# The order of gate and up phases in a pair of experts, with a joint gather and single-pass return of the small result

### Which function is being tuned?

```python
def swiglu(h, w_gate, w_up, w_down):
    return (jax.nn.silu(h @ w_gate) * (h @ w_up)) @ w_down

def moe_swiglu(h, w_router, b_router, w_gate, w_up, w_down):
    ...
    top_val, top_idx = lax.top_k(logits, TOP_K)
    gates = jax.nn.softmax(top_val, axis=-1)
    ...
    for e in range(N_EXPERTS):
        y = y + combine[:, e:e + 1].astype(h.dtype) * swiglu(ht, w_gate[e], w_up[e], w_down[e])
```

### What was edited?

Within each tile of a pair the phases now come as large gate, small gate, large up, small up. The chunks asked for ahead of the routing are therefore 0 to 7 and 16 to 23, and those in places used once are 5, 21, 22 and 23. A new chunk takes the ring slot with the earliest chunk. Both experts' tokens of the next pair are gathered by one series of products 192 columns wide instead of one of 128 and one of 64. The small result is split into a high and a low part (ScalarE, then VectorE) and brought back in single-pass products, two per quarter, instead of one float32 product. PSUM banks and waits are dealt out anew.

```diff
+        ys_hi, _ = place(z2, "ys_hi", [P, NT], f32r)
+        ys_lo, _ = place(z2 + NT, "ys_lo", [P, NT], f32r)
...
-        back_s, z2 = place(z2, "back_s", [P, S])
+        back_s, z2 = place(z2, "back_s", [P, S], f32r)
...
         for i in range(3):
-            ONCE[13 + i] = (once[:, i, :], once_r[:, i, :])
...
+            ONCE[21 + i] = (once[:, i, :], once_r[:, i, :])
+
+        RING_FIRST = (0, 1, 2, 3, 6, 7, 16, 17, 18, 19, 4, 20)
+        FIRST = tuple(range(8)) + tuple(range(16, 24))
+        ASKED = FIRST + tuple(n for n in range(PAIRS * PAIR_CHUNKS) if n not in FIRST)
...
+        for n in ASKED[E_FIRST:]:
+            i = holds.index(min(holds))
+            taken_from[n], ring_at[n] = holds[i], i
...
             if k < E_DOWN:
-                return k // 16 % 2 == 1, "gu"[k // 8 % 2], k // 32, k % 8
+                return k // 8 % 2 == 1, "gu"[k // 16 % 2], k // 32, k % 8
...
         LARGE_GATE = ((0, 1, 2, 3), (4, 5, 6))
-        LARGE_UP = ((4, 5, 6, 7), (2, 3, 7))
-        SMALL_GATE, SMALL_UP = (0, 0), (2, 4)
+        SMALL_GATE = ((4, 5), (7, 0))
+        LARGE_UP = ((6, 7, 0, 1), (1, 2, 3))
+        SMALL_UP = ((2, 3), (4, 0))
...
-                if n >= E_FIRST:
-                    sp.wait_ge(mm_done, C_MOE + before(n) + 1)
+                if n in taken_from:
+                    sp.wait_ge(mm_done, C_MOE + taken_from[n] + 1)
...
+            def small_result(p):
+                dve.wait_ge(sem("s_yhi"), p + 1)
+                nc.vector.scalar_tensor_tensor(out=ys_lo[:, :], in0=PS[:, SMALL_DOWN, :], scalar=st[:, 91:92],
+                                               in1=ys_hi[:, :].bitcast(f32), op0=ALU.mult, op1=ALU.subtract)\
+                    .then_inc(sem("s_ylo"), 1)
...
+            def gather_both(n):
+
+                pe.wait_ge(sem("sm_pick"), n + 1)
+                pe.wait_ge(sem("s_es"), 4 * n)
+                for h in range(2):
+                    for d in range(4):
+                        dc = 4 * h + d
+                        for t in range(TT):
+                            ins = nc.tensor.matmul(both_of(h)[:, d // 2, d % 2, :], xn[:, t, dc * P:(dc + 1) * P],
+                                                   picks_all[:, t, :], start=t == 0, stop=t == 1)
+                    ins.then_inc(sem("moe_gath"), 1)
...
             def back_small(p, banks):
 
-                pe.wait_ge(sem("s_y"), p + 1)
+                pe.wait_ge(sem("s_yhi"), p + 1)
                 for s in range(4):
                     t, r = s // 2, HALF * (s % 2)
-                    nc.tensor.matmul(PS[:, banks[s], :], back_s[r:r + HALF, t * P:(t + 1) * P], ys[r:r + HALF, :],
+                    nc.tensor.matmul(PS[:, banks[s], :], back_s[r:r + HALF, t * P:(t + 1) * P], ys_hi[r:r + HALF, :],
+                                     start=False, stop=False)
+                pe.wait_ge(sem("s_ylo"), p + 1)
+                for s in range(4):
+                    t, r = s // 2, HALF * (s % 2)
+                    nc.tensor.matmul(PS[:, banks[s], :], back_s[r:r + HALF, t * P:(t + 1) * P], ys_lo[r:r + HALF, :],
                                      start=False, stop=True).then_inc(sem("moe_sc"), 1)
```

More of the change, by code:

```diff
@@ L219, in hybrid_trunk @@
         once_gr, _ = place(z, "once_gr", [P, 1, CW], f32r)
-        picks_s, z2 = place(z2, "picks_s", [P, TT, HALF])
         pickg, z2 = place(z2, "pickg", [P, TT, P])
         backT, z2 = place(z2, "backT", [P, S], f32r)
-        back_s, z2 = place(z2, "back_s", [P, S])
+        back_s, z2 = place(z2, "back_s", [P, S], f32r)
+        pickg_s, _ = place(z2, "pickg_s", [P, TT, P])
         rt, _ = place(z2, "rt", [P, 10, TT * NE * NE])
-        pick = cst[:, K_MASK:K_MASK + S].rearrange("p (t s) -> p t s", t=TT)
-        pickg_s = cst[:, K_MASK + S:K_MASK + 2 * S].rearrange("p (t s) -> p t s", t=TT)
+        picks_all = cst[:, K_MASK:K_MASK + TT * (P + HALF)].rearrange("p (t s) -> p t s", t=TT)
+        pick, picks_s = picks_all[:, :, 0:P], picks_all[:, :, P:P + HALF]
         wr = cst[:, K_COS:K_COS + DC * NE].rearrange("p (k n) -> p k n", k=DC)
@@ L250, in hybrid_trunk @@
         assert len(E_SLOTS) == E_RAW - 2 and HIGH0 + E_HI == RAW + STG
[L254 to L258, removed]
+        RING = [raw[:, s, :] for s in E_SLOTS] + [slots[:, i, :] for i in range(2)]
+        RING_R = [w_r[:, s, :] for s in E_SLOTS] + [slots_r[:, i, :] for i in range(2)]
         ONCE = {5: (once_g[:, 0, :], once_gr[:, 0, :])}
         for i in range(3):
-            ONCE[13 + i] = (once[:, i, :], once_r[:, i, :])
[L262 to L272, removed]
+            ONCE[21 + i] = (once[:, i, :], once_r[:, i, :])
+        RING_FIRST = (0, 1, 2, 3, 6, 7, 16, 17, 18, 19, 4, 20)
+        FIRST = tuple(range(8)) + tuple(range(16, 24))
+        ASKED = FIRST + tuple(n for n in range(PAIRS * PAIR_CHUNKS) if n not in FIRST)
+        holds = list(RING_FIRST)
+        loads = [1] * E_RAW
+        ring_at, ring_turn, taken_from = {}, {}, {}
+        for i, n in enumerate(RING_FIRST):
+            ring_at[n], ring_turn[n] = i, 1
+        for n in ASKED[E_FIRST:]:
+            i = holds.index(min(holds))
+            taken_from[n], ring_at[n] = holds[i], i
+            loads[i] += 1
+            holds[i], ring_turn[n] = n, loads[i]
         def pair_chunk(k):
             if k < E_DOWN:
-                return k // 16 % 2 == 1, "gu"[k // 8 % 2], k // 32, k % 8
+                return k // 8 % 2 == 1, "gu"[k // 16 % 2], k // 32, k % 8
             kind = DOWN_TURNS[k - E_DOWN]
@@ L284, in place_of @@
         def place_of(n):
-            return ONCE[n][0] if n in ONCE else RING[round_of(n)[0]]
+            return ONCE[n][0] if n in ONCE else RING[ring_at[n]]
         def place_r(n):
-            return ONCE[n][1] if n in ONCE else RING_R[round_of(n)[0]]
+            return ONCE[n][1] if n in ONCE else RING_R[ring_at[n]]
         def landed(n):
-            return (sem("ex_once"), 16 * len(ONCE)) if n in ONCE else (ex_full[round_of(n)[0]], 16 * (round_of(n)[1] + 1))
+            return (sem("ex_once"), 16 * len(ONCE)) if n in ONCE else (ex_full[ring_at[n]], 16 * ring_turn[n])
         def large_place(g):
@@ L312, in hybrid_trunk, with both_of @@
         LARGE_GATE = ((0, 1, 2, 3), (4, 5, 6))
-        LARGE_UP = ((4, 5, 6, 7), (2, 3, 7))
-        SMALL_GATE, SMALL_UP = (0, 0), (2, 4)
+        SMALL_GATE = ((4, 5), (7, 0))
+        LARGE_UP = ((6, 7, 0, 1), (1, 2, 3))
+        SMALL_UP = ((2, 3), (4, 0))
         SMALL_W = ((NT, NT), (NT, 256))
-        LARGE_DOWN, SMALL_DOWN = 6, 4
-        GATHER, GATHER_S, PICKS = 2, 5, 7
-        BACK, LAST_BACK = (6, 7, 5, 4), (0, 1, 2, 3)
+        LARGE_DOWN, SMALL_DOWN = 6, 5
+        GATHER_S, PICKS = 7, 1
+        BACK, LAST_BACK = (6, 7, 4, 5), (0, 1, 2, 3)
+        def both_of(h):
+            return PS[:, 2 * h:2 * h + 2, 0:2 * (P + HALF)].rearrange("p b (d n) -> p b d n", d=2)
         def e_block(f, low=False):
@@ L356, in hybrid_trunk @@
         L_SPARE = C_MOE + PAIRS * LARGES
+        F_SPARE = [16 * len(range(i, C_MOE, RAW)) for i in range(RAW)]
         SPARE_BACK = (6, 7, 4, 5)
@@ L403, in order_of @@
                 return sp.value_load(order[0:1, bass.ds(p, 1)], min_val=0, max_val=NE - 1)
-            def pair_weights(p, k0, large_e, small_e):
-                for k in range(k0, PAIR_CHUNKS):
-                    expert_chunk(p, k, small_e if pair_chunk(k)[0] else large_e)
             def ring_chunk(n):
-                sp.wait_ge(mm_done, freed[E_SLOTS[n if n < 4 else n - 2]])
+                sp.wait_ge(mm_done, freed[E_SLOTS[ring_at[n]]])
                 expert_chunk(0, n, 0)
-            for n in range(4):
+            for n in (0, 1, 2, 3):
                 ring_chunk(n)
             sp.wait_ge(sem("at_olo"), NH)
-            for n in (4, 5, 13, 14, 15):
+            for n in (4, 5, 21, 22, 23):
                 expert_chunk(0, n, 0)
-            for n in range(6, 12):
+            for n in (6, 7, 16, 17, 18, 19):
                 ring_chunk(n)
             sp.wait_ge(mm_done, C_ROUTE + 1)
-            expert_chunk(0, 12, 0)
+            expert_chunk(0, 20, 0)
             sp.wait_ge(sem("order_set"), 1)
-            pair_weights(0, 16, 0, order_of(PAIRS))
-            for p in range(1, PAIRS):
-                pair_weights(p, 0, order_of(p), order_of(p + PAIRS))
+            large_e, small_e = 0, order_of(PAIRS)
+            for n in ASKED[E_FIRST:]:
+                p, k = n // PAIR_CHUNKS, n % PAIR_CHUNKS
+                if p and k == 0:
+                    large_e, small_e = order_of(p), order_of(p + PAIRS)
+                expert_chunk(p, k, small_e if pair_chunk(k)[0] else large_e)
             def spare_chunk(i, k, e):
@@ L445, in spare_chunk @@
                 sp.dma_start(raw[:, slot, :].rearrange("p (k n) -> p k n", k=src.shape[1]), src)\
-                    .then_inc(sem(f"spare_full{slot}"), 16)
+                    .then_inc(raw_full[slot], 16)
             sp.wait_ge(sem("need_set"), 1)
@@ L461, in _ @@
```

(108 more changed lines are left out.)

3 lines of the change are left out of this document (removed).

### What does the profiler show before the change?

One profiled execution on the slowest core, in us unless ns is written; L12 is line 12 of the kernel. 1 busy time (PEld: TensorE's weight loads), 2 busy tenths in 40 slices (PEclk: granted clock), 3 DMA queues, 4 the chain that ended last, 5 costly groups with the idle time before them and its releaser, 6 DMA issues.

```text
span 1336.3 us, 15885 instructions
## 1 busy us (share of the span) xinstructions
PE 1276.0 (95%) x6208; PEld 899.4 (67%) x6209; DVE 749.7 (56%) x933; ACT 633.7 (47%) x730; POOL 39.0 (3%) x48
## 2 busy tenths in 40 slices
PE   7987999999987989999999999999999999999997
PEld 6765788888875778475847565766656675838572
DVE  5876465444487458464727464736646543837370
ACT  5575562434358537263626353625444533626350
POOL 1012000000002200000000000000000000000000
PEclk9998999999998979999999999999999999999999
DMA  9632455364353458799999999999999999999996
GB/s 341 222 127 65 155 189 189 116 228 149 103 165 136 189 213 318 305 390 411 421 421 421 421 417 417 421 421 420 421 418 417 420 421 420 421 418 418 420 421 251
DMA packets 88757, 422.92 MB, mean 316 GB/s; under 512 B 8561, under 2 KB 15463, under 8 KB 57959
## 3 DMA queue, kind: packets, MB, share of 16 engines
q1 hardware_dynamic: 87468, 419.10, 79.5%
q0 software_dynamic: 992, 2.69, 0.6%
q10 hardware_dynamic: 218, 0.08, 0.0%
HBM read 420.77 MB, written 1.07 MB: 316 GB/s over the span
## 4 chain that ended last, share of the span: by engine, by line
PE 84%; DVE 7%; DMA 4%; ACT 3%; issue 2%; SPq 0%; DVEq 0%; ACTq 0%
PE PS L2151 12%; PE PS L2127 11%; PE PS L2131 11%; PE PS L2128 11%; PE PS L2143 7%; PE PS L1696 7%; PE PS L1700 7%; PE PS L1697 7%; DMA raw<-in_w_down_o_dram 3%; DVE w_r L954 2%; PE PS L2158 1%; PE PS L2067 1%; PE PS L2076 1%; ACT w_r L487 1%; PE PS L1815 1%
## 5 line engine op out<-in xcount | busy, mean ns | idle before, releaser
L1377 DVE TENSOR_TENSOR w_r<-raw,w_r 128x2048 fp32r<-128x2048 f32 (+1 forms) x150 | 314.8, 2102 | 179.3 <-ACT w_r L784 178.8
L784 ACT ACTIVATE w_r<-raw 128x2048 fp32r<-128x2048 f32 (+1 forms) x150 | 264.9, 1766 | 205.9 <-PE PS L2131 118.6
L2127 PE MATMUL PS<-w_r,a_hi 128*128 128x512 f32 x512 | 201.8, 394 | 0.0
L2128 PE MATMUL PS<-w_r,a_lo 128*128 128x512 f32 x512 | 199.9, 390 | 0.0
L2151 PE MATMUL PS<-raw,xs 128*64 128x512 f32 (+1 forms) x856 | 169.9, 543 | 0.0
L954 DVE TENSOR_TENSOR w_r<-raw,w_r 128x2048 fp32r<-128x2048 f32 (+4 forms) x69 | 139.3, 2044 | 40.2 <-ACT w_r L487 40.0
L1696 PE MATMUL PS<-w_r,a_hi 128*128 128x512 f32 (+4 forms) x384 | 144.4, 380 | 6.0 <-DVE a_lo L983 5.1
L1697 PE MATMUL PS<-w_r,a_lo 128*128 128x512 f32 (+4 forms) x384 | 141.9, 373 | 0.0
L487 ACT ACTIVATE w_r<-raw 128x2048 fp32r<-128x2048 f32 (+4 forms) x69 | 115.2, 1719 | 15.4 <-PE PS L1700 12.6
L2151 PEld LDWEIGHTS PS<-raw,xs 128*64 128x64 f32 x856 | 58.8, 137 | 92.8 <-issue 84.2
L2127 PEld LDWEIGHTS PS<-w_r,a_hi 128*128 128x128 f32 x512 | 96.2, 188 | 28.0 <-issue 8.5
(11 more groups left out here) (318 smaller groups left out, 1445.9 us busy)
## 6 DMA issues: line engine op xcount, KB each, us to landing
raw<-in_w_down_o_dram SPq DMA_DIRECT2D x94, 1024.0 KB, 18.8
raw<-in_w_gate_o_dram SPq DMA_DIRECT2D x53, 1024.0 KB, 14.6
raw<-in_w_up_o_dram SPq DMA_DIRECT2D x51, 1024.0 KB, 15.1
raw<-in_w_gate_o_dram SPq DMA_DIRECT2D x53, 768.0 KB, 12.1
raw<-in_w_up_o_dram SPq DMA_DIRECT2D x53, 768.0 KB, 11.7
slots<-in_w_down_o_dram SPq DMA_DIRECT2D x18, 1024.0 KB, 18.3
raw<-in_w_in_e_dram SPq DMA_DIRECT2D x12, 1024.0 KB, 10.5
raw<-in_w_down_e_dram SPq DMA_DIRECT2D x11, 1024.0 KB, 4.8
```

The costliest lines, as they stand in the source:

```text
L784: nc.scalar.activation(w_r[:, high_slot(g), 0:w], place_of(n)[:, 0:w], ACT.Copy).then_inc(hi_done, 1)
L1377: nc.vector.tensor_tensor(place_r(n)[:, 0:w], place_of(n)[:, 0:w], w_r[:, high_slot(g), 0:w], ALU.subtract).then_inc(lo_done, 1)
L2127: nc.tensor.matmul(PS[:, bank, :], xh(x), hi[:, c0:c0 + NT], start=first, stop=False)
L2128: nc.tensor.matmul(PS[:, bank, :], xl(x), hi[:, c0:c0 + NT], start=False, stop=False)
```

### How fast was the old version?

| | before |
|---|---|
| time, median of 3 runs | 1339.09 us (1338.69 to 1341.25) |
| the profiled execution's own time | 1338.47 us |
| its span | 1336.3 us |
| TensorE busy | 1276.0 us (95%) |
| VectorE busy | 749.7 us (56%) |
| ScalarE busy | 633.7 us (47%) |
| read from HBM | 420.77 MB, 316 GB/s over the span |

### Faster or slower?

New time over old: 1.0026, so close to no change.

The change made the kernel slower: 1343.05 us (median of 20 runs, 1339.65 to 1346.31) against 1339.04 us (20 runs, 1336.45 to 1342.84). The ratio is 1.0026, with a 95% interval of 1.0018 to 1.0035.

A forecast was written before the change was run, and what follows sets the result against it. The prediction took the stream of expert weights to bound the kernel from about 620 us; 2 us gained at the stream's start and 0.9 us lost in the tail made 1.1 us less, about 1338.0 us, range 1334.0 to 1341.0 us.

The forecast's parts named there:

- What bounds the kernel: From about 620 us to the end: the stream of expert weights bounds it, 2.48 us per 1.05 MB chunk at 422 GB/s.
- TensorE's slack: Last pair's first down chunk: TensorE itself was said to wait 15.17 us for weights.
- The step that failed: Inside a pair: the joint gather and other TensorE savings fall into its wait for weights and should bring nothing.
- The strongest way to a slower end: Eight phase changes per pair: late slots open a second stream hole, about 1 us each; 1343 us; slower's chance 0.18.
- The start of the stream: Early expert loads: the 10.2 us hole moves to about 549 to 559 us; faster-freed slots ahead gain 2 us.
- The tail: Kernel's end: VectorE first makes the low part (0.64 us), then four additions follow instead of two; 0.9 us lost.
- Gain: Ahead of the moved hole at the stream's start: 2 us gained, carried by the stream to the end.

### Why was the prediction wrong?

It forecast 1338.0 us, most likely no change, with a range to 1341.0 us; 1343.05 us came out, slower beyond the interval.

**What bounds the kernel: the stream was right, TensorE's slack was not.** The prediction held that the stream of weights bounds the experts and that TensorE itself waits for weights, 15.17 us at the first down chunk of the last pair. The stream does fill the experts from about 620 us on, at 417 to 422 GB/s before and, but for one stretch of 410, after. But the 15.17 us (1246.28 to 1261.45 us) are the way of the third down chunk from its request to its landing, which ScalarE began to split at 1261.47 us; TensorE was busy nearly all that time. These are the windows of the kernel before (length, then busy us of TensorE) and that split:

```profile
1240.00:1250.00 10.00, 10.00 (x62) 4.57 (x64) 1.38 (x2) 2.06 (x4) 0.00 (x0) 1.00 1.02 418
1250.00:1260.00 10.00, 9.16 (x54) 4.39 (x51) 1.56 (x1) 2.92 (x2) 0.00 (x0) 1.00 1.01 420
```

```profile
1261.47 1.92 ACT L784 ACTIVATE w_r<-raw 128x2048 fp32r<-128x2048 f32 x1 [0.56 <-DMA raw<-in_w_down_o_dram]
```

TensorE's records show a wait of 0.84 us at that place, and 6.9 us in all from 560 us to the end. So there was little waiting on TensorE for anything to fall into.

The step that failed was built on it: that what lies on TensorE inside a pair falls into its waits for weights and so costs or brings nothing. Work that itself stands in a queue behind a wait for weights does cost. In the changed program two of the three low parts of the hidden values stand on VectorE behind the splits of the first two down chunks, and the third high part stands on ScalarE behind the first of these splits. So they are made only after those chunks have arrived, and TensorE may not begin the down phase without them. In the last pair it waited 5.63 us, and its first down product came 7.74 us instead of 2.05 us after the chunk's split began. That chunk it ran mostly at a granted clock of 0.50: 4.49 us to the next chunk's first product (1265.79 to 1270.28 us), where the same chunk took 2.84 us at a clock of 1.00 in the kernel before with only the order of these parts changed. From there TensorE's products lead to the end, so the delay stays. The 6.9 us between the two profiled spans add up from 2.7 us ahead of the experts, 1.2 us less from the first expert load to the split of the last pair's first down chunk, 5.7 us more from that split to the first down product, and 0.3 us less from there to the end.

This is the main cause, shown both ways. With the high and low parts put ahead of those splits, and all else of the change kept, the kernel took 1337.96 us (0.9994 of the kernel before, 0.9983 to 1.0005). With the kernel before changed in nothing but the same order, it took 1344.16 us (1.0037, 1.0026 to 1.0049). The order of the phases explains why the parts came to stand there: large up, which produces their input, now ends at chunk 55 instead of 47, only four chunks ahead of the first down split's place in the queue (60).

**The strongest way to a slower end named another mechanism.** It was told as slots that come free late at changes of phase, about 1 us of stream in each pair, 1343 us; the range ended at 1341.0 us, short of it. That its time is nearly the measured one is luck: the stream of the changed kernel shows a clear dip only once after the start (410 GB/s from 860 to 900 us, where the kernel before has 421, about 1 us). The dip follows TensorE's wait of 5.50 us at the same step in the second pair (until 845.45 us). The kernel before with only the order changed has 406 GB/s in that stretch, the changed kernel with the parts ahead 422. So slots that came free late are the likely reason, as a small consequence of the same order. Only when a third split was put ahead of the last low part did the stream come out late by several us: 1350.23 us, with rates of 408 to 414 GB/s in three stretches.

**The start of the stream: right in kind, small in size.** The prediction held that the pause of 10.2 us between two loads near the start of the stream would not close but move, and that 2 us gained ahead of it would be carried to the end. The pause moved by 14 us, counted from the first expert load after the routing, and kept 10.18 us. From the first expert load after the routing to ScalarE's split of the last pair's first down chunk, the kernel before took 758.90 us (497.60 to 1256.50), the changed one 757.71 us, the one with the parts ahead 757.44 us: 1.2 to 1.5 us less, not 2.

**The tail: mis-sized.** The term for the end of the kernel, where the small result is brought back and added, was 0.9 us lost, on the reading that only two of four additions were left once the float32 products had ended. VectorE's timeline shows that all four were left, before (first) as after (second and third line):

```profile
1328.62 2.48 DVE L1513 TENSOR_TENSOR X<-X,PS 128x512 f32<-128x512 f32 x4 [25.86 <-PE PS L2105]
```

```profile
1334.03 0.75 DVE L1533 SCALAR_TENSOR_TENSOR ys_lo<-PS,st,ys_hi 128x512 fp32r<-128x512 f32 x1 [24.68 <-ACT ys_hi L856]
1335.37 2.48 DVE L1541 TENSOR_TENSOR X<-X,PS 128x512 f32<-128x512 f32 x4 [0.60 <-PE PS L2149]
```

From ScalarE's read of the small result to the end of the additions it was 4.38 us (1326.72 to 1331.10) and is 4.54 us (1333.31 to 1337.85): 0.16 us lost. The first addition began 1.90 us after that read before and 2.06 us now: the low part (0.75 us) and the single-pass products take about as long as the float32 products did.

Gain and tail together make about 1.0 to 1.3 us less, and with the high and low parts ahead of the splits the median stood 1.2 us under that of the kernel before. That agrees, but its interval includes no change, so it is not shown.

### What carries over to other kernels?

When phases are moved, place their small instructions with an eye on the queue of every engine, not on the data alone: ask of each wait for a transfer what stands behind it in the same queue, and whether another engine needs that. VectorE's 15 us of idling behind a transfer cost nothing here; once short instructions that TensorE needed stood behind such a wait of 8 us, TensorE's down phase began 5.7 us later. Slack in waiting for weights absorbs extra work only if that work can run while the weights are awaited, and only if the slack is there: read it from the engine's own idle time, not from the length of a transfer in the chain.

### What did the runs show of the hardware?

The granted clock of TensorE fell to 0.50 (the lower of its two levels, 1.2 GHz) from 1264 to 1269 us, after TensorE had been idle from about 1260 us; single products of 512 columns took 0.63 us instead of 0.39 us in the records, until about 1269 us. The length of the wait alone did not decide it. In the kernel before with the new order alone, a wait of 3.21 us in the last pair left the clock at 1.00, but one of 3.22 us in the second pair was followed by 0.66 from 845 to 850 us; in the changed kernel with the parts ahead of the splits, 0.73 from 1045 to 1050 us followed a wait of 1.89 us in the third pair.

The first expert load after the routing was asked for at 497.60 us in the kernel before and 497.74 us in the changed kernel with the parts ahead of the splits, but at 500.34 us in the changed kernel, 500.40 us in the kernel before with the parts behind, and 500.54 us in the changed kernel with one split more. Both values occur with the old order of phases and with the new, and the shift is there from about 281 us on, long before the part that was changed. But the three later ones are the three kernels with the parts behind the splits, and one trace of each does not show whether that is chance; what makes the shift stays open. Counted from that load to the end, the changed kernel took 4.2 us more than the kernel before (842.9 against 838.7 us), near the 4.0 us of the medians; so 2.7 of the 6.9 us between the two profiled spans are not of the experts' making.
